# Sparse-attention layer on 8 cores: K half steps between the logits, a third K block on x's first half, last output quarter on ScalarE and GpSimd

**Profile.** One profiled execution on the slowest core, in us unless ns is written; L12 is line 12 of the kernel. 1 busy time (PEld: TensorE's weight loads), 2 busy tenths in 40 slices (PEclk: granted clock), 3 DMA queues, 4 the chain that ended last, 5 costly groups with the idle time before them and its releaser, 6 DMA issues.

```text
span 186.9 us, 2864 instructions; the slowest of 8 cores (185.9 to 186.9 us)
## 1 busy us (share of the span) xinstructions
PE 178.8 (96%) x970; PEld 151.3 (81%) x970; DVE 127.3 (68%) x321; ACT 127.8 (68%) x227; POOL 115.9 (62%) x72
## 2 busy tenths in 40 slices
PE   7799999999989999999999999999999999999980
PEld 7588888898768888888888888999878878889960
DVE  1455832369878988778898978915367888696453
ACT  4377775475587678876687787249638889998460
POOL 2222200070792968899949999539993787899900
PEclk9999999999999999999999999999999999999999
DMA  5999999958992555648657069995546564691003
GB/s 126 261 335 328 341 348 295 363 166 211 305 250 70 162 174 153 166 73 274 184 89 250 1 170 297 328 309 193 159 146 235 196 204 168 232 334 75 0 4 112
DMA packets 13871, 37.79 MB, mean 202 GB/s; under 512 B 1808, under 2 KB 4496, under 8 KB 13856
## 3 DMA queue, kind: packets, MB, share of 16 engines
q1 hardware_dynamic: 13712, 37.34, 64.5%
q10 hardware_dynamic: 144, 0.26, 0.4%
HBM read 34.39 MB, written 0.52 MB: 187 GB/s over the span
## 4 chain that ended last, share of the span: by engine, by line
PE 90%; DMA 3%; ACT 2%; DVE 1%; issue 1%; SPq 0%; DVEq 0%; ACTq 0%
PE banks L642 20%; PE banks L644 20%; PE banks L643 20%; PE banks L775 8%; PE banks L947 4%; PE banks L932 4%; PE banks L921 3%; DMA first_b<-x_first 3%; PE banks L730 1%; PE banks L729 1%; PE banks L719 1%; PE banks L715 1%; PE banks L713 1%; PE banks L796 1%; PE banks L797 1%; ACT banks L1065 1%
## 5 line engine op out<-in xcount | busy, mean ns | idle before, releaser
L553 POOL TENSOR_TENSOR wlo<-wraw,whi 128x1024 fp32r<-128x1024 f32 x18 | 43.0, 2401 | 18.2 <-ACT whi L986 18.2
L642 PE MATMUL banks<-whi,xh 128*128 128x512 f32 x72 | 28.1, 391 | 0.0
L644 PE MATMUL banks<-whi,xl 128*128 128x512 f32 x72 | 28.0, 390 | 0.0
L643 PE MATMUL banks<-wlo,xh 128*128 128x512 f32 x72 | 28.0, 389 | 0.0
L986 ACT ACTIVATE whi<-wraw 128x1024 fp32r<-128x1024 f32 x20 | 20.8, 1052 | 6.5 <-DMA wraw<-units 6.5
L553 POOL TENSOR_TENSOR more_lo<-more_raw,more_hi 128x1024 fp32r<-128x1024 f32 x9 | 21.4, 2394 | 5.2 <-ACT more_hi L986 5.2
L642 PE MATMUL banks<-xh,whi 128*128 128x512 f32 x52 | 20.5, 395 | 0.0
L643 PE MATMUL banks<-xl,whi 128*128 128x512 f32 x52 | 20.3, 390 | 0.0
L644 PE MATMUL banks<-xh,wlo 128*128 128x512 f32 x52 | 20.3, 390 | 0.0
L1107 ACT ACTIVATE junk_low<-key,cand 128x512 bf16<-128x512 f32 (+1 forms) x16 | 13.3, 829 | 6.7 <-DVE cand L1351 4.9
L1107 ACT ACTIVATE junk_high<-key,cand 128x512 bf16<-128x512 int16 (+1 forms) x16 | 12.3, 770 | 5.6 <-DVE cand L1351 4.2
(11 more groups left out here) (237 smaller groups left out, 469.3 us busy)
## 6 DMA issues: line engine op xcount, KB each, us to landing
wraw<-units SPq DMA_DIRECT2D x24, 512.0 KB, 5.1
more_raw<-units SPq DMA_DIRECT2D x9, 512.0 KB, 5.3
rows<-x_rows SPq DMA_DIRECT2D x8, 512.0 KB, 16.2
xraw<-xT SPq DMA_DIRECT2D x6, 512.0 KB, 11.1
whi_raw<-units SPq DMA_DIRECT2D x4, 512.0 KB, 6.7
adm<-admit SPq DMA_DIRECT2D x2, 512.0 KB, 5.1
iqraw<-w_iq_tables SPq DMA_DIRECT2D x1, 532.0 KB, 19.5
iqraw<-w_iq SPq DMA_DIRECT2D x1, 520.0 KB, 17.5
```

Of the source, the lines that this page charges most:

```text
L553: g.tensor_tensor(unit_lo(n), unit_raw(n), unit_hi(n).bitcast(F32), ALU.subtract).then_inc(S["w_lo"], 1)
L642: mm(acc, lh, rh, start=first, stop=False)
L643: mm(acc, lh, rl_, start=False, stop=False)
L644: return mm(acc, ll, rh, start=False, stop=last)
```

**Old kernel.**

- median of 3 runs: 188.78 us (188.71 to 188.97)
- profiled execution: 188.74 us
- its span, slowest core (7): 186.9 us
- spans of the 8 cores: 185.9 to 186.9 us
- mean granted TensorE clock: 0.992 to 0.999 of full speed
- busy: TensorE, VectorE, ScalarE, GpSimd: 178.8, 127.3, 127.8, 115.9 us

**Reference program.**

```
xn   = rms_norm(x, norm_pre_g)                       # x: 1024 x 1024, f32
proj = xn @ w_in                                     # 1024 x 4420
h, b_gate, c_gate, z_conv, q, k, v, z_attn, q_idx, k_idx, w_idx = split(proj)
y_conv = b_gate * causal_conv3(c_gate * h) * silu(z_conv)
q, k, q_idx, k_idx = rope(first quarter of every head's dims)
logits = einsum("qhd,sd->qhs", q_idx, k_idx) * 64 ** -0.5     # 4 heads
score  = einsum("qh,qhs->qs", w_idx * 0.5, relu(logits))      # inadmissible: -inf
sel    = top 256 keys of each query
y_attn = softmax attention of q on the selected k, v * silu(z_attn)   # 8 heads x 64
y      = concat(y_conv, y_attn) @ w_out
out    = x + rms_norm(y, norm_post_g)
```

**Modification.**

- Start: block cb 2 joins blocks 0 and 1 on each half of x for the first row block (`for cb in range(3)`). Its weights come with those of the other two blocks, 128 columns in `first_w` and 128 in `first_b`; the load `third_early` of 256 columns is gone. ScalarE rounds them in two pieces and GpSimd splits them in two pieces.
- Logits: half steps of block cb 3 stand ahead of each logit from the third on. ScalarE rounds units 4, 5 and 6 between the ReLUs, after relu 0, 3 and 5, and rounds the fourth-block pieces ahead of the copies of rbc, not behind them. The loads of those pieces and of unit 4 are issued earlier. GpSimd's kiH rest moves behind its split of the first of those pieces.
- Output: VectorE multiplies by the gains in PSUM; it finishes columns 0 to 767. The last 256 columns are scaled by ScalarE and added to x by GpSimd.
- All inputs lie in one DRAM tensor, in the order of the loads. Four semaphores become two.

```diff
-GAIN_A, X_A, KI_A, W_A = parts(KB, HALF, HD, FIRST)
-X_B, KI_B, W_B = parts(HALF, 3 * HD, FIRST)
+GAIN_A, X_A, KI_A = parts(KB, HALF, HD)
+X_B, KI_B, W_B = parts(HALF, 3 * HD, FIRST + P)
...
-                sp.dma_start(first_a[:, 0:W_A.start], t_in["first_a"]).then_inc(first_loaded[0], 16)
-                sp.dma_start(first_a[:, W_A], t_in["first_w"]).then_inc(S["first_w_loaded"], 16)
+                sp.dma_start(first_a[:], t_in["first_a"]).then_inc(first_loaded[0], 16)
+                sp.dma_start(first_w0[:], t_in["first_w"]).then_inc(S["first_w_loaded"], 16)
                 sp.dma_start(first_b[:, X_B], t_in["x_first"]).then_inc(first_loaded[1], 16)
-                sp.dma_start(unit_raw(2)[:, EARLY], t_in["third_early"]).then_inc(early_loaded, 16)
                 sp.dma_start(first_b[:, X_B.stop:], t_in["first_b"]).then_inc(first_loaded[2], 16)
...
+                for n in (2, 3):
+                    sp.dma_start(unit_raw(n)[:, FOURTH], t_in["fourth"][n - 2]).then_inc(second_loaded[n], 16)
                 sp.wait_ge(S["ki_sum"], 2)
...
-                for n in (2, 3):
-                    sp.dma_start(unit_raw(n)[:, FOURTH], t_in["fourth"][n - 2]).then_inc(second_loaded[n], 16)
+                load_unit(4)
...
                 sp.wait_ge(S["iq_psum"], 1)
                 sp.dma_start(adm[:], t_in["admit"]).then_inc(S["adm_loaded"], 16)
-                load_unit(4)
...
-            pool.wait_ge(S["early_hi"], 1)
-            g.tensor_tensor(unit_lo(2)[:, EARLY], unit_raw(2)[:, EARLY], unit_hi(2)[:, EARLY].bitcast(F32), ALU.subtract).then_inc(S["early_lo"], 1)
+            for a in range(2):
+                raw, hi, lo = third_w(a)
+                pool.wait_ge(S["early_hi"], a + 1)
+                g.tensor_tensor(lo, raw, hi.bitcast(F32), ALU.subtract).then_inc(S["early_lo"], 1)
...
+            pool.wait_ge(S["residual_loaded"], 32)
+            pool.wait_ge(S["last_scaled"], 1)
+            g.tensor_tensor(oS[:, LAST_COLS], oS[:, LAST_COLS], xr[:, LAST_COLS], ALU.add).then_inc(S["last_ready"], 1)
...
                 mm(ki_bank(n), wi2[:, 0, :], xh[:, 0, cols], start=True, stop=False)
                 pe.wait_ge(S["first_hi"], 1)
-                for cb in range(2):
+                for cb in range(3):
+                    if cb == 2:
+                        pe.wait_ge(S["early_hi"], 1)
                     mm(k_bank(cb, n), w_hi[cb], xh[:, 0, cols], start=True, stop=False)
...
-            k_second(0, 2)
...
             logits(1)
-            pe.wait_ge(S["k_raw"], 3)
-            logits(2)
-            logits(3)
             pe.wait_ge(S["rbc_ready"], 2)
             pe.wait_ge(S["r_built"], 2)
             mm(pb[7][:, 0:OWN], ones[:], r_diag[:], start=True, stop=True).then_inc(S["r_psum"], 1)
             k_second(0, 3, (0,))
-            logits(4)
-            logits(5)
+            pe.wait_ge(S["k_raw"], 3)
+            logits(2)
             k_second(0, 3, (1,))
-            logits(6)
-            k_second(1, 3, (0,))
-            logits(7)
-            k_second(1, 3, (1,))
-            for k in (2, 3):
-                k_second(k, 3)
+            logits(3)
+            for j in range(4, len(LOGITS)):
+                half_step = j - 2
+                k_second(half_step // 2, 3, (half_step % 2,))
+                logits(j)
+            k_second(3, 3)
...
             for n in range(2):
+                round_fourth(2 + n)
                 act.wait_ge(S["rbc_psum"], n + 1)
                 A(rbc[:, half[n]], pb[7], ACT.Copy).then_inc(S["rbc_ready"], 1)
-                if n:
-                    relu(0)
-                round_fourth(2 + n)
-            for j in range(1, len(LOGITS)):
+            for j in range(len(LOGITS)):
                 relu(j)
+                if j == 0:
+                    round_unit(4)
                 if j == 1:
-                    round_unit(4)
-                if j == 3:
                     act.wait_ge(S["r_psum"], 1)
                     A(rb[:], pb[7][:, 0:OWN], ACT.Copy).then_inc(S["r_ready"], 1)
-            for n in (5, 6):
-                round_unit(n)
+                if j == 3:
+                    round_unit(5)
+                if j == 5:
+                    round_unit(6)
...
+            act.wait_ge(S["out_step"], 3)
+            act.wait_ge(S["out_scaled"], 3)
+            A(oS[:, LAST_COLS], out_psum(2), ACT.Copy, scale=rstdo[:]).then_inc(S["last_scaled"], 1)
             act.wait_ge(S["out_ready"], 2)
+            act.wait_ge(S["last_ready"], 1)
             nc.scalar.dma_start(out[:, HALF:DM], oS[:, HALF:DM]).then_inc(S["stored"], 16)
...
-                V.tensor_tensor(oS[:, cols], out_psum(part), gP[:, cols], ALU.mult).then_inc(S["out_scaled"], 1)
+                V.tensor_tensor(out_psum(part), out_psum(part), gP[:, cols], ALU.mult).then_inc(S["out_scaled"], 1)
...
-            dve.wait_ge(S["out_scaled"], 3)
-            for n in range(2):
-                cols = slice(n * HALF, (n + 1) * HALF)
-                V.scalar_tensor_tensor(oS[:, cols], oS[:, cols], rstdo[:], xr[:, cols], ALU.mult, ALU.add).then_inc(S["out_ready"], 1)
+            dve.wait_ge(S["out_scaled"], 2)
+            for part, (_, cols) in enumerate(OUT_PARTS[0:2]):
+                V.scalar_tensor_tensor(oS[:, cols], out_psum(part), rstdo[:], xr[:, cols], ALU.mult, ALU.add).then_inc(S["out_ready"], 1)
...
-    aps = {n: nc.dram_tensor(n, a.shape, mybir.dt.from_np(a.dtype), kind="ExternalInput").ap() for n, a in maps[0].items()}
+    memory = nc.dram_tensor("inputs", (sum(sizes),), F32, kind="ExternalInput").ap()
```

More of the change, by code:

```diff
@@ L86 @@
 HALVES = 3
-EARLY = slice(0, 2 * P)
 FIRST_X = slice(0, 2 * P)
@@ L96, in parts @@
     return [slice(a, b) for a, b in zip(at, at[1:])]
-GAIN_A, X_A, KI_A, W_A = parts(KB, HALF, HD, FIRST)
-X_B, KI_B, W_B = parts(HALF, 3 * HD, FIRST)
+GAIN_A, X_A, KI_A = parts(KB, HALF, HD)
+X_B, KI_B, W_B = parts(HALF, 3 * HD, FIRST + P)
 IQ_HALVES = parts(KB // 2 * IQC, KB // 2 * IQC)
 IQ_TABLES = parts(KB * IQC, KB, RH, RH)[1:]
+LOAD_ORDER = ("first_a", "first_w", "x_first", "first_b", "x_second", "first_rest", "xT", "w_ki", "x_rows", "w_iq", "w_iq_tables", "third_rest", "third",
+              "fourth", "rot", "admit", "own_T", "taps", "units", "post_gains")
 KI_PARTS = (slice(0, 1), slice(1, 4), slice(4, 8))
@@ L145 @@
 OUT_PARTS = ((0, slice(0, HALF)), (1, slice(HALF, HALF + 2 * P)), (5, slice(HALF + 2 * P, DM)))
+LAST_COLS = OUT_PARTS[-1][1]
 LOGITS = [(h, n) for h in range(IH) for n in range(2)]
@@ L201, in build @@
         junk_high, _, _ = place("junk_high", [P, SEQ], BF16, o_kd)
-        first_a, _, e = place("first_a", [P, W_A.stop], F32, o_key)
+        first_a, _, e = place("first_a", [P, KI_A.stop], F32, o_key)
         first_b, _, e = place("first_b", [P, W_B.stop], F32, e)
@@ L205, in build @@
         gain = first_a[:, GAIN_A]
+        first_w0, _, _ = place("first_w0", [P, FIRST + P], F32, o_rbc)
         kt, _, _ = place("kt", [P, SEQ], I32, o_kd)
@@ L280, in build @@
         pb = [banks[:, b, :] for b in range(8)]
-        names = """ki_tables_loaded tables_loaded xg_loaded xo_loaded adm_loaded adm2_loaded taps_loaded xr_loaded gP_loaded
+        names = """ki_tables_loaded tables_loaded conv_loaded xo_loaded adm_loaded adm2_loaded residual_loaded
             wi_first ramp first_w_loaded ki_swapped stored consts_ready ident_ready x_hi x_lo wi_hi wi_lo iqw_hi iqw_lo
@@ L288, in build @@
             r_built r_psum r_ready h_ready u_ready conv_step tz_ready gated y_conv s_psum s_masked p_ready t_psum
-            t_hi t_lo p_inv ga_scaled o_psum o_other o_step o_summed y_attn gzT_psum yc_hi yc_lo ya_hi ya_lo out_unit out_psum out_sq out_step out_std out_scaled out_ready""".split()
+            t_hi t_lo p_inv ga_scaled o_psum o_other o_step o_summed y_attn gzT_psum yc_hi yc_lo ya_hi ya_lo out_unit out_psum out_sq out_step out_std out_scaled out_ready last_scaled last_ready""".split()
         S = {n: sem(n) for n in names}
@@ L295, in build @@
         ki_w_loaded = sem("ki_w_loaded")
-        early_loaded = sem("early_loaded")
         iq_w_loaded = [sem(f"iq_w_loaded{a}") for a in range(2)]
@@ L329, in first_w, with third_w @@
         def first_w(a):
-            raw = (first_a[:, W_A], first_b[:, W_B])[a]
+            raw = (first_w0[:], first_b[:, W_B])[a][:, 0:FIRST]
             return raw, whi[:, 0, a * FIRST:(a + 1) * FIRST], wlo[:, 0, a * FIRST:(a + 1) * FIRST]
+        def third_w(a):
+            raw = (first_w0[:], first_b[:, W_B])[a][:, FIRST:FIRST + P]
+            return raw, unit_hi(2)[:, a * P:(a + 1) * P], unit_lo(2)[:, a * P:(a + 1) * P]
         def iq_raw(a):
@@ L507, in _ @@
                     sp.dma_start(table[ROT:P, :], t_in["rot"][a][ROT:P, :]).then_inc(S["tables_loaded"], 16)
-                sp.dma_start(xg[:], t_in["own_T"]).then_inc(S["xg_loaded"], 16)
-                sp.dma_start(taps[:], t_in["taps"]).then_inc(S["taps_loaded"], 16)
+                sp.dma_start(taps[:], t_in["taps"]).then_inc(S["conv_loaded"], 16)
```

(57 more changed lines are left out.)

**Outcome.** New time over old: 1.0161, so slower.

| | before | after |
|---|---|---|
| median of 6 runs | 188.87 us (188.70 to 189.30) | 192.16 us (190.79 to 192.29) |
| ratio | | 1.0161, 95% interval 1.0131 to 1.0190 |
| profiled execution | 188.74 us | 192.15 us |
| span of the slowest core (7) | 186.9 us | 190.4 us |
| spans of the 8 cores | 185.9 to 186.9 us | 187.5 to 190.4 us |

The kernel became 3.3 us slower. The page after, the chain of waits, answers to the earlier trace rows: 4 points went from TensorE to others, GpSimd among them.

The account below looks back on a forecast made before the run. TensorE was taken as the bound, busy 178.8 of 186.9 us. Start 0.45, logits 0.6 and tail 0.1 make 1.15 us off 188.78, less about 0.1 for new small waits: 187.7 us, range 187.1 to 188.6.

Parts of the forecast that it names:

- The step that failed: Behind the logits: the last logit and the search end about 0.6 us later, hidden because the bias is used late.
- The logits' own saving: At the logits: TensorE's 0.61 us wait for VectorE to free a bank should go, -0.6 us.
- The start: Before x_first's second half: third-block matmuls fill 0.69 of 0.96 us idle, 64 KB more weights cost 0.25 us; counted -0.45 us.
- Joining the inputs into one tensor: At the kernel's inputs: putting all of them into one tensor was counted as nothing.
- The tail: Behind the last matmul: VectorE's 1.41 us shortens, but the chain with ScalarE and GpSimd is nearly as long; -0.1 us.
- The other side that the forecast named: Late first loads, TensorE outrunning GpSimd's splits, GpSimd's add holding the last store: 189.2 us; slower was given 0.08.

**Why the prediction was wrong.**

The forecast was 187.7 us, a gain of 1.1; the kernel took 192.16 us against 188.87.

- **Main cause: the search starts later, and ScalarE rounds the next weights only inside it.** The search is the 32 counting steps behind the logits that find each row's threshold. With K half steps ahead of each logit, and a unit's rounding ahead of a ReLU, its first count moved from 62.79 to 65.25 us on core 7. ScalarE rounds V's first unit behind three counts of that search, GpSimd can split it only then, and TensorE, which had 0.33 us to spare there, waited 2.0 us on every core. The restart makes it 2.2 us, and on five of eight cores the granted clock then fell (on core 7 to 0.57 over four microseconds), for 1.6 us more. The logits part alone on the kernel before took 191.70 us, 2.75 more than the kernel before beside it; with the logits part put back, the changed kernel took 189.79 us, 0.84 more. The two make 3.6 us, of which the whole change showed 3.3. Rounding five units one or two steps earlier in the changed kernel brought 189.26 us.
- **The step that failed:** the forecast had the last logit, and the search with it, about 0.6 us later, and held that the search hides this, as its result, the bias, is used late. Both halves missed. Size: on core 7 the last logit started 2.12 us later, 0.95 us of it beyond the 1.17 us of a late start (three more half steps of K stand ahead of it, 0.68 us each, less the 1.09 us saved), and the rounding of unit 6 ahead of relu 6 added 0.34 us: 1.29 us, not 0.6, apart from the late start. Slack: it was measured at one user of the search, the bias, the mask that the search makes for the attention scores. It was ready 5.9 us before VectorE used it:

```profile
119.59 1.22 DVE L1370 SCALAR_TENSOR_TENSOR bias<-banks,adm 128x1024 bf16<-128x1024 f32 x1
...
126.70 1.23 DVE L1400 CUSTOM_DVE_ANT_0 Pr<-banks,bias 128x1024 f32<-128x1024 f32 x1 [4.57 <-PE banks L921]
```

The nearest operations that hung on the search had 0.33 us (the split of V's first unit) and 0.98 us (the last V tiles, split behind the search, whose PSUM banks the first C unit writes). Both came out as waits, the second as soon as the first was mended.
- The Trainium skill says, in PSUM — Partial Sum Buffer, section Engine vs sequencer instructions, that the queues of ScalarE, VectorE and GpSimdE are strict FIFO. The trace agrees: the weights' rounding, whose data had nothing to do with the search, moved by 2.46 us with the counts ahead of it in ScalarE's program.
- **The logits' own saving was right where it acts.** The 0.61 us wait vanished, and from the second row block to the first Q unit TensorE took 48.6 to 48.8 us on seven cores against 49.7: 1.0 us, more than the 0.6 forecast. On core 2 it was 49.65, 0.48 us of it a wait at the first logit for a split on VectorE. The saving does not reach the end: TensorE comes earlier to splits and banks that are not ready earlier, and with the logits part alone and the roundings earlier the kernel took 188.69 us, ratio 0.9999 (0.9976 to 1.0021).
- **The start, forecast at -0.45 us, came out as a loss.** With start, output and input tensor changed and the logits as before, the kernel took 189.79 us beside 188.95: +0.8. The idle of 0.96 us was filled, but it stood on core 7 alone; the other cores had 0 to 0.66 us there, and the median core gained about 0.1 us (from 11.16 to 11.02 us at the second row block). And the slowest core sets the time, while the forecast was made from one core.
- **What made the start's slowest cores late.** In the changed kernel cores 3, 4 and 7 reached the second row block at 12.5 to 12.6 us: the eleven matmuls of the first half ran 0.43 us apart, to 9.3 to 10.1 us, where the other cores were at 0.23 us by 7.2. The old order has eight there. Spans over 1.0 us behind the five fastest cores of their run were 5 of 144 in the kernel before and 21 of 80 with the new start and the old logits. Two more warm-up matmuls on top brought 10 of 80, which suggests that this spacing is part of it, though the time of 189.28 us, ratio 1.0028 (1.0003 to 1.0054), cannot be told from the 1.0038 (1.0019 to 1.0058) without them. What keeps a core at 0.43 us is open; it was seen on 7 of 40 profiled cores with the new start and seven warm-up matmuls, and on 2 of 24 with the old start, which reached the second row block at 12.3 and 12.4 us. TensorE stood still 0.15 to 0.5 us ahead of or among its first matmuls on cores 3, 4 and 7, but core 5 stood still 0.67 and 0.39 us and ran at 0.23 us at once, and with one unit rounded earlier core 2 had no such standstill and ran all eleven 0.43 us apart. A second part: on five of 48 profiled cores with the new start TensorE reached the second row block before it was rounded and waited 0.4 to 1.1 us; on none of 24 with the old. Why late cores became more frequent is not settled either: the weights' piece of 192 KB ahead of x, in place of 128, was not tried by itself.
- The Trainium skill, in TensorE: Matmul & The Clock Gate, section Wait — 56ns, not 53.3ns?, gives back-to-back matmuls of 512 columns 426.7 ns apart cold and 215.7 ns warm. The trace agrees with the first (0.43 us); in place of the second it measures 0.23 us, and the measurement decides.
- **Joining the inputs into one tensor as nothing:** right as far as measured. With V's first unit rounded early, one tensor took 190.73 us and separate ones 190.52, within the scatter of the runs.
- **The tail, forecast at -0.1 us:** right. From the last tile's first square to the issue of the last store, core 7 took 3.92 us before and 3.86 after; VectorE's 1.41 us became 1.14, but ScalarE's 0.47 and GpSimd's 0.72 us follow each other and end as late. The last store then landed 0.4 us sooner on that core (2.5 against 2.9 us); nothing here tests why.
- **The other side that the forecast named, at 189.2 us:** first pieces landing 0.5 us late, TensorE outrunning GpSimd's splits, GpSimd's add holding the last store by 0.3 us. On core 7 TensorE did outrun a split, but because the split came 2.46 us later, through the search, while TensorE came 0.08 us later. GpSimd's add ended there 0.19 us behind VectorE.

**What to carry to other kernels.**

When work is put off on one engine, list everything that stands behind it in every in-order queue, not only the readers of its result: here a weight's rounding that had no part in the search hung on it with 0.33 us to spare. For each, take the spare time from the trace (end of the producer against start of the consumer), and the smallest one is the budget of the delay. What the same change saves on the consumer's side comes off that budget: here 1.09 us. Where the slowest of several cores counts, read the same idle time on all of them: a gap that is filled gains nothing if one or two cores in eight start late.

**What was not expected of the hardware.**

- A wait of 2.0 us in the midst of dense matmuls was followed by a lower granted clock on five of eight cores, and by none on three; with the logits part alone, on three of eight. On core 7 of the changed kernel the clock was 0.57 over four microseconds, and matmuls stood 0.43 us apart from 74.31 us, 1.5 us behind the restart, to 77.29. Waits of 0.9 and 0.7 us, and of 0.8 to 1.3 us, lowered it on no core in the profiles of those kernels.
- At the start (0 to 12 us, cores 3 and 7 of the changed kernel) the granted clock reads 1.00 in every slice, while matmuls of 512 columns stand 0.43 us apart, twice the 0.23 us of later. There the spacing tells the level and the column does not.
